# Hybrid diffusion step, first projection of layer 0: turns of the modulation rows moved, more products of ones, row copies behind root copies

## What was changed

The turns of rows 3 to 7 move from between the second and third chunk of tile k to a place ahead of its first chunk; that of row 2 stays where it was, ahead of the third chunk of tile 0. Three products of ones become eleven; they and the spreading now stand ahead of row product 1 and its turn. On ScalarE the copies of rows 1 and 2 move behind the copies of the root, between the making of `h_hi` of tile 0's chunks.

```diff
@@ scalar_start @@
             high_half(act, 0, 0)
             copy_row(0)
             high_half(act, 0, 1)
-            copy_row(1)
-            copy_row(2)
...
             copy_rstd(1)
             make_high(0)
             copy_rstd(2)
+            copy_row(1)
             make_high(1)
+            copy_row(2)
             make_high(2)
@@ tensor_start @@
             turn_row(0)
             sums(1)
             sums(2)
+            keep_warm(11)
+            for c in range(NCH):
+                spread(c)
             make_rows(1)
             turn_row(1)
-            keep_warm(3)
-            for c in range(NCH):
-                spread(c)
             make_rows(2)
             for k in range(KT):
+                if 0 < k < KT - 2:
+                    turn_row(k + 2)
                 project(k, 0)
                 if k + AHEAD < KT:
                     make_rows(k + AHEAD)
                 project(k, 1)
-                if k + 2 < KT:
-                    turn_row(k + 2)
+                if k == 0:
+                    turn_row(2)
                 project(k, 2)
```

## The program it belongs to

```python
def rmsnorm(x, g):
    xf = x.astype(jnp.float32)
    y = xf * lax.rsqrt(jnp.mean(xf * xf, axis=-1, keepdims=True) + EPS)
    return (y * g.astype(jnp.float32)).astype(x.dtype)

def modulate(x, cond, g, w_mod, b_mod):
    mod = jax.nn.silu(cond) @ w_mod + b_mod
    shift, scale, gate = jnp.split(mod[:, None, :], 3, axis=-1)
    return rmsnorm(x, g) * (1 + scale) + shift, gate

def project(x, cond, g, w_mod, b_mod, w_in):
    h, gate = modulate(x, cond, g, w_mod, b_mod)
    return split_proj(h @ w_in), gate
```

## Baseline

| what | value |
|---|---|
| median of 3 runs | 1208.31 us (1206.9 to 1209.03) |
| the profiled execution, its span | 1207.1 us, 1205.3 us |
| TensorE (PE) busy | 1168.8 us, 97% |
| PE in 27 to 35 us | 5.08 of 8.00 us, granted clock 0.85 |
| PE in 35 to 40 us | 5.00 of 5.00 us, granted clock 0.66 |
| PE in 65.4 to 72 us | 6.40 of 6.60 us, granted clock 0.74 |
| PE in 72 to 80 us | 3.63 of 8.00 us, granted clock 1.00 |
| PE waiting for `h_lo` in `project` (L653) | 15.1 us in 6 waits for L750, 2.9 us in one for L738 |
| first product of the rest of the layer (L1175) | at 88.78 us |

### One profiled run, no edit

One profiled execution on the slowest core, in us unless ns is written; L12 is line 12 of the kernel. 1 busy time (PEld: TensorE's weight loads), 2 busy tenths in 40 slices (PEclk: granted clock), 3 DMA queues, 4 the chain that ended last, 5 costly groups with the idle time before them and its releaser, 6 DMA issues.

```text
span 1205.3 us, 19947 instructions
## 1 busy us (share of the span) xinstructions
PE 1168.8 (97%) x7982; PEld 1104.9 (92%) x7982; DVE 606.8 (50%) x1359; ACT 459.5 (38%) x1022; POOL 364.5 (30%) x284
## 2 busy tenths in 40 slices
PE   7679999999999999999999999999999999999997
PEld 6469898988998999999999999998999999999997
DVE  4545794675763542252385453676334452324256
ACT  4452454554354111142263354555445311114233
POOL 1005140146271213223351423114524212222343
PEclk9989999999999999999999999999999999999999
DMA  9503231241321112214461201122212011222235
GB/s 362 195 3 110 88 113 60 71 154 60 136 75 36 36 35 92 88 61 159 148 205 41 90 19 64 56 95 90 64 32 76 18 38 50 88 92 79 107 104 179
DMA packets 41995, 110.58 MB, mean 92 GB/s; under 512 B 5936, under 2 KB 20400, under 8 KB 40624
## 3 DMA queue, kind: packets, MB, share of 16 engines
q1 hardware_dynamic: 37872, 105.38, 25.3%
q10 hardware_dynamic: 4032, 3.93, 0.9%
HBM read 99.08 MB, written 10.22 MB: 91 GB/s over the span
## 4 chain that ended last, share of the span: by engine, by line
PE 88%; DVE 1%; issue 0%; DVEq 0%; ACT 0%; ACTq 0%
PE psum L1175 71%; PE psum L1185 5%; PE psum L1204 5%; PE psum L1193 5%; PE psum L1212 1%; PE psum L1221 1%; PE psum L1230 0%; PE psum L1322 0%; DVE prob L1732 0%; PE psum L186 0%; DVE xy L1492 0%; DVE prob L1651 0%; PE psum L1238 0%; DVE xy L1777 0%; PE psum L1313 0%
## 5 line engine op out<-in xcount | busy, mean ns | idle before, releaser
L291 POOL TENSOR_TENSOR w_lo<-w_raw,w_hi 128x512 fp32r<-128x512 f32 x144 | 203.2, 1432 | 658.5 <-ACT w_hi L285 655.4
L1175 PE MATMUL psum<-h_hi,w_hi 128*128 128x384 f32 x1680 | 350.8, 343 | 0.5 <-ACT w_hi L285 0.5
L1175 PE MATMUL psum<-h_lo,w_hi 128*128 128x384 f32 x1680 | 350.1, 340 | 0.0
L1175 PE MATMUL psum<-h_hi,w_lo 128*128 128x384 f32 x1680 | 326.8, 335 | 0.0
L1175 PEld LDWEIGHTS psum<-h_hi,w_hi 128*128 128x128 f32 x1680 | 286.7, 188 | 13.6 <-issue 9.4
L1175 PEld LDWEIGHTS psum<-h_hi,w_lo 128*128 128x128 f32 x1680 | 294.8, 188 | 0.0
L1175 PEld LDWEIGHTS psum<-h_lo,w_hi 128*128 128x128 f32 x1680 | 290.1, 188 | 4.1 <-issue 4.0
L285 ACT CAST w_hi<-w_raw 128x512 fp32r<-128x512 f32 x144 | 81.9, 618 | 161.8 <-PE psum L1175 143.7
L1059 ACT ACTIVATE prob<-prob,stat 128x512 f32<-128x512 f32 (+2 forms) x144 | 96.4, 671 | 84.7 <-DVE stat L1651 84.5
L1066 ACT COPY prob<-psum 128x512 f32<-128x512 f32 (+1 forms) x144 | 75.2, 544 | 27.1 <-PE psum L1193 26.6
L1661 DVE TENSOR_SCALAR prob<-prob,stat 128x512 f32<-128x512 f32 (+1 forms) x144 | 82.1, 570 | 6.5
(11 more groups left out here) (128 smaller groups left out, 1104.7 us busy)
## 6 DMA issues: line engine op xcount, KB each, us to landing
w_raw<-in_w_tiles SPq DMA_DIRECT2D x72, 512.0 KB, 3.3
xy<-in_w_mod SPq DMA_DIRECT2D x32, 512.0 KB, 4.2
table<-in_rpb SPq DMA_DIRECT2D x48, 192.0 KB, 3.4
slots<-in_w_mod SPq DMA_DIRECT2D x8, 1024.0 KB, 7.6
table<-in_w_tiles SPq DMA_DIRECT2D x16, 512.0 KB, 3.4
xy<-in_xT SPq DMA_DIRECT2D x8, 576.0 KB, 7.7
slots<-in_xT SPq DMA_DIRECT2D x8, 384.0 KB, 4.8
x_kept<-xy SPq DMA_DIRECT2D x8, 384.0 KB, 5.3
```

The source lines that it names most:

```text
L291: nc.gpsimd.tensor_tensor(w_lo[:, w % 2, a:b], RAW[raw_at(w)][:, a:b], w_hi[:, w % 2, a:b], ALU.subtract).then_inc(s.lo_ready, 1)
L1175: return nc.tensor.matmul(psum[:, bank, 0:CH], a[:, w % 2, k, :], h[:, k, cols], start=(turn == 0 and k == order[0]), stop=(turn == 2 and ...
```

## Measured

The kernel now needs 0.63% less time.

The changed kernel takes 1200.03 us (median of 4 runs, 1198.69 to 1201.68) beside 1207.61 us (4 runs, 1206.48 to 1209.03) of the kernel before: a ratio of 0.9937, 95% interval 0.9917 to 0.9957. Run once more (last experiment), it gave 0.9935 (0.9922 to 0.9949). The profiled execution took 1198.69 us, its span is 1196.9 us.

A forecast was written before the change was run, and what follows sets the result against it. TensorE was taken to bound the kernel, waiting for other engines only in the first 89 us. Gains of 2.1 + 1.4 + 0.8 + 3 + 1 = 8.3 us, less 0.3 us, gave 1200.3 us, range 1198.0 to 1204.0.

The forecast's parts named there:

- The strongest other side: Start: eleven products run at low clock, which falls again in long tiles; kernel ends at 1209.5 us; chance of slower 0.03.

The follow-up runs named there:

- last experiment: The changed kernel run once more with no edit, beside the kernel before: 1200.77 us against 1207.40 us, ratio 0.9935 (0.9922 to 0.9949).

## Review

### Why the prediction was right

The kernel was predicted to go from 1208.31 to 1200.3 us, within 1198.0 to 1204.0; it took 1200.03 us, beside 1207.61 of the kernel before. Two reorderings made the gain, and each was tried by itself: on ScalarE the copies of the spread root (the root copies) went ahead of the copies of modulation rows 1 and 2, worth 3.3 us at equal clock, and on TensorE the turn (transposition) of row 7 went ahead of tile 5, worth 3.5 us. Single executions differ with the mean granted clock (0.987 to 0.995); "at equal clock" means the difference that a fit over 77 executions leaves, in which 0.001 of mean clock costs 0.94 us. At equal clock the whole change is worth 6.2 us. The mechanisms were right; that the time was met within 0.3 us is partly luck, since executions of the changed kernel spread from 1198.06 to 1202.18 us, and the predicted gain of 8.0 us was measured as 7.6 us and, run once more, as 6.6 us.

1. *The root copies stood behind the copy of modulation row 2, and without that tile 0 begins 2.1 us earlier.* Right, and this is one main cause: with only ScalarE's two row copies put back ahead of the root copies the changed kernel took 1204.40 us instead of 1200.77, 3.3 us more at equal clock. In the traces the first product of tile 0 came at 32.35 us instead of 34.97 (2.6 us, 0.3 of them because the inputs came earlier in that execution). TensorE's part of the reordering, spreading earlier, is worth nothing measurable without it: that kernel is no faster than the one with only the turns moved (1204.93 us). Whether ScalarE's part could do without it was not tried.

2. *The low clock behind the wait of 2.9 us goes too, 1.4 us.* Right in size: tile 0 took 7.24 us at a granted clock of 1.00 instead of 8.72 us at 0.80. It is no accident of one trace: in the three traces with the old order of ScalarE, all with that wait, tile 0 took 8.72, 9.98 and 9.62 us; in the five without the wait 7.24 to 7.27 us. That fits the Trainium skill, "TensorE: Matmul & The Clock Gate", section "What's actually happening", by which the clock is throttled after idleness and activity releases it.

3. *Moving the turns gains nothing in tiles 1 to 3; the chain there is row product, row copy, two ScalarE passes, subtraction.* Right: tile 1 took 7.26 us before and 7.24 us after, and with the turns alone moved 7.27 us. The trace of the changed kernel shows what binds: in tile 1 ScalarE waits 3.83 us for the row product, and VectorE 3.94 us for ScalarE's second pass. VectorE's work on the turn was moved into slack.

```profile
41.97 0.37 ACT L554 COPY prob<-psum 128x256 f32<-128x256 f32 x1 [3.83 <-PE psum L618]
...
45.41 1.36 DVE L752 TENSOR_TENSOR h_lo<-slots,h_hi 128x1152 fp32r<-128x1152 f32 x1 [3.94 <-ACT slots L572]
```

4. *In tile 4 it gains 0.8 us, because of a low clock.* Right: 8.73 us fell to 7.82 us, both at a low clock. In that tile the clock fell with the row product and stretched the second chunk, so that the turn behind it came late and became the later of two paths: VectorE's last subtraction began at 72.89 us, 0.8 us behind the end of the ScalarE pass that it also needs (72.06 us), in the kernel before:

```profile
70.44 1.62 ACT L572 ACTIVATE slots<-xy,mods 128x1024 f32<-128x1024 f32 x2
...
72.89 1.35 DVE L750 TENSOR_TENSOR h_lo<-slots,h_hi 128x1152 fp32r<-128x1152 f32 x1
```

That holds over the traces: a tile with such a fall took 8.73 to 8.83 us in three cases with the turn inside and 7.82 to 8.02 us in four with it in front; at full clock it took 7.25 us either way. It does not hold for every low clock: where the clock fell in the first chunk already, the row product itself came late, and a tile took 8.54 and 8.73 us with the turn inside, 8.39 and 8.89 us with it in front.

5. *In tile 5, which has no row product, the turn set the pace; in front of the tile it gains 3 us.* Right, and this is the other main cause: tile 5 fell from 6.79 to 3.23 us (3.6 us), and of all moved turns that of row 7 alone brought 3.5 us at equal clock: with it and the new start, and the other turns put back, the kernel took 1201.61 us; with every turn put back 1205.55 us. The term was 0.6 us too small: the whole wait of 3.16 us went, and the turn's own two products left the tile (TensorE busy 3.63 us before, 3.23 us after). But 3.6 us is the gain at full clock. In three of the six traces with this turn in front the low clock fell on tile 5, which then took 4.81 to 4.83 us; in the other three it took 3.23 to 3.26 us.

The prediction added 1 us for the low clock behind that wait, in tile 6: right in size, 4.58 us at a granted clock of 0.68 became 3.37 us at 1.00, and 3.13 to 3.37 us in all six traces. Tiles 4 to 6 together took 20.1 us before and 14.4 to 15.2 us in the five traces with all turns moved, 4.9 to 5.7 us less; the prediction had 4.8 us (0.8 + 3 + 1).

What the prediction did not name is why that wait was so long: VectorE's small addition behind the turn ran into GpSimd's subtraction of the weights and took 0.99 us instead of 0.16, some 0.8 of the 3.16 us. In the changed kernel the turn's work on VectorE is over before GpSimd starts.

The timeline of the kernel before at that place:

```profile
76.80 1.28 POOL L291 TENSOR_TENSOR w_lo<-w_raw,w_hi 128x512 fp32r<-128x512 f32 x1 [47.40 <-ACT w_hi L285]
...
77.11 0.99 DVE L720 TENSOR_TENSOR mods<-small,mods 128x4 f32<-128x4 f32 x1
```

The addition of four columns ends at 78.10 us, just behind GpSimd's instruction (78.08). This agrees with the Trainium skill, "SBUF — State Buffer", section "Who interferes with whom": a VectorE instruction with two SBUF inputs contends with a GpSimd instruction that reads SBUF, and the one that comes second is blocked.

6. *What is won in the first 89 us mostly stays; low clocks elsewhere take back 0.3 us.* The first part is right: from the first product of the rest of the layer to the end, all seven traces with any part of the change took 1117.7 to 1117.9 us, though they came there between 79.0 and 86.8 us. The 0.3 us is too small for the profiled execution: there the rest of the layer begins 9.7 us earlier, and a fall of the clock near 1152 us, in work that the change does not touch, took back 1.6 us on fourteen products. That fall stands in all seven traces and is missing in the only one of the kernel before; whether that is chance or an effect of the change stays open. Over all executions the order of work is worth 6.2 us at equal clock and the higher mean clock (0.9926 instead of 0.9910) about 1.5 us (1.6 times the 0.94 us that 0.001 of mean clock costs); the prediction had 5.9 us of order (2.1 + 0.8 + 3) and 2.1 us of clock (1.4 + 1 - 0.3).

7. *The strongest other side: the eleven products run at a low clock and win nothing.* It half came true and cost little. With three products instead of eleven the kernel took 1200.78 us, no different; in one execution the eleven ran at a low clock, took 4.18 us instead of 2.70 and kept the spreading about 1 us behind the root. That part of the change is worth nothing that these runs can measure.

What stays open: the parts do not add up. The new start brought 1.4 us by itself at equal clock (1205.55 us, interval 0.9963 to 1.0007 of before) and 2.6 us on top of the moved turns (6.2 less 3.5, before rounding). In the one trace of the start by itself the old wait of 3.16 us ahead of tile 6 was followed by a slow tile of 5.92 us, which the moved turns remove; whether that is the rule was not tried. The size of the clock's share rests on 10 and 32 executions spread from 0.991 to 0.995 and from 0.987 to 0.995, and is uncertain by about half (0.0016 with a standard error of 0.0007).

### What to carry to other kernels

In an engine that takes its list in order, look for an instruction that waits for a late producer while ready work of the critical chain stands behind it: here two small copies (0.37 us each) stood ahead of the root copies, which began at 33.03 us with them in front (spreading from 27.59 us) and at 27.67 us without (spreading from 26.70 us). When a loop's stages change, ask tile by tile what ends last: a turn that cost nothing in tiles 1 to 3 set the pace of tile 5, which lacked the product beside it. And where the mean clock moves single executions by as much as the change does, compare at equal clock, and compare the lengths of stages at full clock, before crediting a part.

### What the runs showed of the hardware

- One kernel's executions spread by 0.7%, in step with the mean granted clock: the kernel before took 1204.04 us at a mean of 0.995 and 1212.34 us at 0.987.
- The same wait of 0.93 us with the same work around it was followed by a granted clock of 0.55 (from 1152 to 1155.5 us) in the changed kernel, and by one of 1.00 in the kernel before; the fourteen products behind it took 4.2 us in all seven traces with any part of the change and 2.7 us in the kernel before. The Trainium skill, "TensorE: Matmul & The Clock Gate", section "What's actually happening", says that the gate's timing runs free of the kernel's start; no run here could set that phase, so the traces do not show whether it made the difference.
- Tiles in which TensorE waits some 2.4 of 7.24 us ran at full clock three times in a row (tiles 1 to 3), and the next one, behind a wait of 2.51 us, at 0.78.
- A VectorE addition of 128x4 took 0.99 us instead of 0.16 while a GpSimd subtraction of 1.28 us ran. In the changed kernel a VectorE subtraction was first (71.02 us) and GpSimd's, begun at 71.47 us, took 2.06 us.
